# Opening and tail reordered, and the first seven tiles of x loaded from SyncE's queue

## What was changed

The seven loads of x (tiles 0 to 6) are issued by SyncE right after the constants; GpSimd issues weights alone, the v piece in two halves with a semaphore each. TensorE's opening has a new order: half projections of v first, transposes of tiles 0 to 6 into the three banks that attention uses later (`take_early`), tile 6's qb and qa ahead of the first scores, g0 to g3 between the attention steps. ScalarE, VectorE and GpSimd have matching orders, with the tables' exponentials cut into parts. The gains multiplied into W_pg come later and in two parts. In the tail some steps of ScalarE and VectorE change places. The work itself is the same. The diff, cut to its core:

```diff
+    early_banks = Banks(3)
     bank_of = banks.bank
+    psum = ps_mm + [ps_s[:, 0:512], ps_s[:, 512:1024], ps_o]
...
+            def take_early(key, *let_go):
+                i, before = early_banks.take(key, let_go)
+                bank_of[key] = 5 + i
+                for s_, n_ in before:
+                    pe.wait_ge(s_, n_)
+                early_banks.ended(key)
+                return psum[5 + i]
+
+            def early_free(*which):
+
+                for i in which:
+                    for s_, n_ in early_banks.let_go[i]:
+                        pe.wait_ge(s_, n_)
...
-                    if t <= 5:
+                    if t <= 6:
                         pe.wait_ge(ld_win[ri], 16)
                     if t == 6 and not early:
                         pe.wait_ge(d_m2, 1)
                     elif t <= 7:
                         pe.wait_ge(d_xT, t + 1)
                     bank_free = take_lazily((nm, t), *freed(nm, t))
+                elif nm == "v" and t < 3:
+                    pe.wait_ge(ld_v2, 16)
...
+                    if c == 3 and nm == "v" and t < 7 and hi == 8:
+                        pe.wait_ge(ld_v2, 16)
...
-                bank = take(("xt", t), (d_xT, t + 1)).bitcast(BF16)
+                bank = (take_early if t < 7 else take)(("xt", t), (d_xT, t + 1)).bitcast(BF16)
...
             x_tr(0); x_tr(1)
-            inproj(0, "v"); inproj(1, "v")
-            x_tr(2); x_tr(3)
-            inproj(2, "v"); inproj(3, "v")
-            x_tr(4); x_tr(5)
-            inproj(4, "v"); inproj(5, "v")
-            inproj(0, "k"); inproj(1, "k"); inproj(2, "k")
+            inproj(0, "v", 0, 4); inproj(1, "v", 0, 4)
+            x_tr(2)
+            inproj(2, "v", 0, 4)
+            inproj(0, "v", 4, 8); inproj(1, "v", 4, 8); inproj(2, "v", 4, 8)
+            x_tr(3)
+            inproj(3, "v", 0, 4)
+            x_tr(4)
+            inproj(3, "v", 4, 8)
+            inproj(4, "v")
+            inproj(0, "k"); inproj(1, "k")
+            x_tr(5)
+            inproj(2, "k"); inproj(3, "k")
+            inproj(4, "k", 0, 4)
             k_tr(0)
-            inproj(3, "k")
+            inproj(4, "k", 4, 8)
+            inproj(5, "v", 0, 4)
             k_tr(1)
+            inproj(5, "v", 4, 8)
+            k_tr(2)
+            inproj(5, "k")
+            k_tr(3)
             inproj(3, "a")
-            inproj(4, "k")
-            k_tr(2)
-            inproj(4, "a")
-            inproj(5, "k")
-            k_tr(3); a_tr(3)
-            inproj(5, "a")
+            x_tr(6)
+            inproj(4, "a"); inproj(5, "a")
             k_tr(4)
-            inproj(4, "qb")
-            a_tr(4)
-            inproj(5, "qb")
-            k_tr(5); a_tr(5)
+            inproj(4, "qb", 0, 4)
+            a_tr(3)
+            inproj(4, "qb", 4, 8)
+            k_tr(5); a_tr(4)
+            inproj(5, "qb", 0, 4)
+            a_tr(5)
+            inproj(5, "qb", 4, 8)
+            inproj(6, "qb", early=True)
+            inproj(4, "qa", 0, 4)
             q_tr(4, "qb")
-            inproj(4, "qa")
+            inproj(4, "qa", 4, 8)
+            inproj(5, "qa")
             q_tr(5, "qb")
-            x_tr(6)
-            inproj(5, "qa")
+            inproj(6, "qa", early=True)
+            inproj(4, "za", 0, 4)
             q_tr(4, "qa")
-            q_k_there(4, 0); scores(4, 0)
-            inproj(4, "za", 0, 4)
-            q_tr(5, "qa")
+            inproj(4, "za", 4, 8)
+            q_k_there(4, 0); early_free(0, 1); scores(4, 0)
+            inproj(5, "za", 0, 4)
             q_k_there(4, 1); scores(4, 1)
-            inproj(4, "za", 4, 8)
-            pv(4, "A", 0, [0])
+            inproj(5, "za", 4, 8)
+            early_free(2); pv(4, "A", 0, [0])
             q_k_there(4, 2); scores(4, 2)
...
-            xs(0); xs(1); xs(2); xs(3)
-            v_out(0); v_out(1)
-            xs(4)
-            v_out(2); v_out(3)
+            xs(0); xs(1); xs(2)
+            v_out(0); v_out(1); v_out(2)
+            xs(3); xs(4)
+            v_out(3); v_out(4)
...
-            tables()
+            ka_out(3); kb_out(5)
+            ka_out(4)
             sq(4, "qb")
-            kb_out(4); ka_out(4)
+            ka_out(5)
             sq(5, "qb")
-            kb_out(5); ka_out(5)
+            sq(6, "qb")
+            tables_a(0, 0, 4)
             q_out(4, "qb")
             sq(4, "qa")
+            tables_a(0, 4, 8)
+            sq(5, "qa")
             q_out(5, "qb")
...
             v_out(SM)
+            e(t, 2)
             sq(SM, "k")
-            e(t, 2)
             e(t, 3)
             sq(SM, "a"); va_out(SM)
+            e(t, 4)
             h_cast(t - 1); h_sum(t - 1)
-            e(t, 4)
             sq(SM, "qa")
             e(t, 5)
             kb_out(SM); ka_out(SM)
+            e(t, 6)
             sq(SM, "qb")
-            e(t, 6)
             act.mul(skbT, skbT, gcol[:, 2:3])._wait_ge(tr_sk, 16 * 4).then_inc(a_kb, 1)
...
             norm(SM, "a"); a_keep(SM)
             ss(SM, "qa")
             h_sum(t - 1)
+            em(t, 2)
             norm(SM, "qa")
-            em(t, 2)
+            em(t, 3)
             ss(SM, "qb")
             norm(SM, "qb")
-            em(t, 3)
...
-            gow(t, 0); gow(t, 1)
             s_em(0)
             s_em(1)
+            gow(t, 0); gow(t, 1)
+            on(SM, 0, slice(0, 64))
             gob(t, 0); merge(t, 0); gob(t, 1); merge(t, 1)
-            on(SM, 0, slice(0, 64))
             on(SM, 1, slice(0, 64))
...
+            def v_load(c0, c1, s_):
+                i = PIDX["v"]
+                pool.dma_start(out=W_in[i][:, c0:c1, :].rearrange("p c n -> p (c n)"),
+                               in_=w_in[i][:, c0 * 512:c1 * 512]).then_inc(s_, 16)
...
-            pool.dma_start(out=ident[:], in_=identd).then_inc(ld_ident, 16)
-            xh_load(0); xh_load(1)
-            w_load("v")
-            xh_load(2); xh_load(3)
-            x_load(4); x_load(5)
             pool.memset(mhalf[:], -0.5).then_inc(p_con, 1)
             pool.memset(xcon[:, 0:1], 1.0 / 1024.0)
             pool.memset(xcon[:, 1:2], 4.0 / 1024.0)
             pool.memset(xcon[:, 2:3], 64 * EPS / 1024.0).then_inc(p_con, 1)
+            pool.dma_start(out=ident[:], in_=identd).then_inc(ld_ident, 16)
+            v_load(0, 4, ld_win[PIDX["v"]])
+            v_load(4, 8, ld_v2)
             w_load("k")
+            w_load("a")
             pool.memset(vb.rearrange("p s h e -> p (s h) e")[:, :, 64:65], 1.0)
             pool.memset(va.rearrange("p s h e -> p (s h) e")[:, :, 64:65], 1.0).then_inc(p_con, 1)
-            w_load("a")
+            w_load("qb")
             rx(0)
+            w_load("qa")
+            rx(1)
             pool.dma_start(out=stage[:, 0:2304], in_=tabd).then_inc(ld_tab, 16)
-            rx(1)
-            w_load("qb")
-            x_load(6)
-            rx(2); rx(3)
-            w_load("qa")
+            rx(2)
+            w_load("za")
+            rx(3)
+            w_load("zb")
+            rx(4)
+            w_load("g0")
+            rs(0, "k")
+            rs(1, "k"); rs(2, "k")
+            rx(5)
+            rs(3, "k"); rs(4, "k")
+            rs(3, "a")
+            rs(5, "k")
+            rs(4, "a"); rs(5, "a")
+            w_load("g1")
+            rx(6)
+            w_load("g2")
+            rs(4, "qb")
+            rs(5, "qb")
+            w_load("g3")
+            rs(6, "qb")
+            rs(4, "qa")
             pool.dma_start(out=t1[:], in_=xm[3 * 128:4 * 128, :]).then_inc(ld_x7, 16)
-            rx(4); rx(5)
-            w_load("za"); w_load("zb")
-            rs(0, "k")
-            w_load("g0")
-            rs(1, "k")
-            rs(2, "k")
-            w_load("g1")
-            rs(3, "k")
-            rs(3, "a")
-            rs(4, "k")
-            w_load("g2")
-            rs(4, "a")
-            rs(5, "k")
-            w_load("g3")
-            rs(5, "a")
-            rs(4, "qb")
+            rs(5, "qa")
             rows(W_ow, w_ow, 0, 4, ld_ow)
-            rs(5, "qb")
-            rs(4, "qa")
-            rx(6)
+            rs(6, "qa")
             p_load(4); p_load(5)
-            rs(5, "qa")
             pool.wait_ge(m_xt, 7)
             rows(W_ob, w_ob, 0, 4, ld_ob)
-            cut(4)
-            gated(4, 0); gated(4, 1)
...
             sp.dma_start(out=cons[:], in_=consd).then_inc(ld_cons, 16)
+            for t in range(M0):
+                sp.dma_start(out=X_of(t), in_=xh[t * 128:(t + 1) * 128, :]).then_inc(ld_xh[t], 16)
+            for t in range(M0, 7):
+                sp.dma_start(out=xball[:, t % 3, :], in_=xm[(t - M0) * 128:(t - M0 + 1) * 128, :]).then_inc(ld_xe[t % 3], 16)
             z_turn(6, 0)
```

More of the change, by code:

```diff
@@ L319, in x_tr @@
                 i.then_inc(m_xt, 1)
-                banks.ended(("xt", t))
+                if t >= 7:
+                    banks.ended(("xt", t))
             def k_tr(t):
-                bank = take(("tk", t), (a_kb, nkv(t))).bitcast(BF16)
```

(191 more changed lines are left out.)

93 lines of the change are left out of this document (41 added, 52 removed).

## What the kernel has to compute

```python
u = rms_norm(h, g_in) @ w_in          # 1024 -> qa ka va za qb kb vb zb ga gb
# A: 8 q heads, 2 kv heads, own 64-row chunk + 2 before, distance penalty, sinks
# B: 8 heads, own chunk + 8 before, learned bias by clipped distance
oa, ob = band_attention(qa, ka, va), band_attention(qb, kb, vb)
branch_a = (oa * silu(za)) @ w_o_win
branch_b = (ob * silu(zb)) @ w_o_band
h = h + (sigmoid(ga) * branch_a + sigmoid(gb) * branch_b) @ w_out
gate = sigmoid(rms_norm(h, g_ple) @ w_ple_gate)
return h + gate * (p @ w_ple)
```

## Where the time went without the edit

| | |
|---|---|
| time, median of 3 (lowest, highest) | 1267.62 us (1264.73, 1295.23) |
| time of the profiled execution | 1268.78 us |
| its span on the slowest core (all cores) | 1267.2 us (1253.4 to 1267.2) |
| TensorE busy | 1178.8 us, 93% |
| VectorE busy | 726.5 us, 57% |
| ScalarE busy | 639.6 us, 50% |
| GpSimd busy | 470.4 us, 37% |
| mean granted TensorE clock, slowest core | 0.974 |
| TensorE in the chain that ended last | 84% |

### Profiler output for the unedited kernel

One profiled execution on the slowest core, in us unless ns is written; L12 is line 12 of the kernel. 1 busy time (PEld: TensorE's weight loads), 2 busy tenths in 40 slices (PEclk: granted clock), 3 DMA queues, 4 the chain that ended last, 5 costly groups with the idle time before them and its releaser, 6 DMA issues.

```text
span 1267.2 us, 24062 instructions; the slowest of 8 cores (1253.4 to 1267.2 us)
## 1 busy us (share of the span) xinstructions
PE 1178.8 (93%) x8216; PEld 569.0 (45%) x8216; DVE 726.5 (57%) x1491; ACT 639.6 (50%) x983; POOL 470.4 (37%) x517
## 2 busy tenths in 40 slices
PE   4777888999999999999999999999999999998677
PEld 2333444444444444444444444444444444443333
DVE  3444454555666566666556556665666666665444
ACT  3454344555555555555555555555555555554332
POOL 3533122334443344444333344433444443334420
PEclk9888999999999999999999999999999999999978
DMA  9999104333333333333333333333333333432730
GB/s 194 202 168 163 18 3 102 82 76 75 69 77 67 77 83 83 79 75 79 78 83 83 75 76 69 77 66 77 83 83 79 75 79 94 99 92 64 113 95 26
DMA packets 177750, 108.82 MB, mean 86 GB/s; under 512 B 155808, under 2 KB 161056, under 8 KB 175424
## 3 DMA queue, kind: packets, MB, share of 16 engines
q1 hardware_dynamic: 159520, 73.17, 23.6%
q0 software_dynamic: 18112, 34.12, 16.9%
HBM read 80.83 MB, written 21.50 MB: 81 GB/s over the span
## 4 chain that ended last, share of the span: by engine, by line
PE 84%; DVE 4%; issue 4%; POOL 3%; DMA 2%; ACT 2%; SPq 1%; DVEq 0%; ACTq 0%; POOLq 0%
PE psmm L302 46%; PE psmm L440 25%; PE pso L419 4%; PE pss L387 4%; PE psmm L457 2%; POOL st L1735 2%; PE pss L378 1%; DMA W_in<-w_in 1%; DVE st L1258 1%; DMA y<-xb 1%; ACT ET L992 1%; ACT scr L935 1%; PE psmm L851 1%; DVE qkn L1289 0%; PE psmm L698 0%
## 5 line engine op out<-in xcount | busy, mean ns | idle before, releaser
L302 PE MATMUL psmm<-W_in,xT 128*128 128x512 bf16 (+1 forms) x2776 | 648.7, 375 | 8.2 <-DVE qkn L1289 6.3
L302 PEld LDWEIGHTS psmm<-W_in,xT 128*128 128x128 bf16 x2776 | 246.1, 99 | 259.5 <-issue 24.4
L992 ACT ACTIVATE ET<-pss 128x1024 bf16<-128x1024 f32 x213 | 217.3, 1020 | 145.3 <-PE pss L387 122.1
L1735 POOL TENSOR_TENSOR st<-st,mhalf 128x8 f32<-128x8 f32 (+1 forms) x137 | 193.4, 1416 | 46.8 <-DVE st L1262 43.7
L1006 ACT ACTIVATE tg<-psmm,st 128x512 bf16<-128x512 f32 x128 | 87.9, 687 | 192.7 <-PE psmm L302 192.7
L1746 POOL TENSOR_TENSOR zs<-ont,zs 128x256 bf16<-128x256 f32 x126 | 84.0, 667 | 199.8 <-DVE ont L1357 199.8
L1331 DVE TENSOR_TENSOR ET<-ET,tabAs 128x1024 bf16<-128x1024 bf16 x64 | 44.0, 688 | 129.6 <-ACT ET L992 129.6
L440 PE MATMUL psmm<-W_pg,actT 128*128 128x512 bf16 x512 | 117.4, 383 | 0.0
L440 PE MATMUL psmm<-W_out,actT 128*128 128x512 bf16 x512 | 116.4, 380 | 0.5 <-DVE actT L1436 0.4
L935 ACT ACTIVATE scr<-psmm 128x512 f32<-128x512 f32 (+1 forms) x137 | 70.8, 518 | 73.0 <-PE psmm L302 65.8
L1419 DVE SCALAR_TENSOR_TENSOR psmm<-t1t,psmm 128x512 f32<-128x512 f32 x64 | 41.7, 693 | 103.6 <-PE psmm L457 103.6
(11 more groups left out here) (185 smaller groups left out, 1343.4 us busy)
## 6 DMA issues: line engine op xcount, KB each, us to landing
y<-xb SPq DMA_DIRECT2D x32, 512.0 KB, 2.9
xb<-xm SPq DMA_DIRECT2D x29, 512.0 KB, 3.7
W_in<-w_in POOLq DMA_DIRECT2D x10, 1024.0 KB, 29.8
xT<-xmT POOLq DMA_DIRECT2D x28, 256.0 KB, 3.9
W_out<-xh POOLq DMA_DIRECT2D x4, 512.0 KB, 10.9
pT<-pmT POOLq DMA_DIRECT2D x32, 64.0 KB, 2.4
W_out<-w_out POOLq DMA_DIRECT2D x2, 1024.0 KB, 13.0
W_pg<-w_pg POOLq DMA_DIRECT2D x2, 1024.0 KB, 12.2
```

What stands on the lines that cost most here:

```text
L302: i = pe.matmul(bank[:, 0:w], xa[:, c * 128:(c + 1) * 128], W_in[ri][:, c, :], start=(c == 0), stop=(c == 7))
L992: act.activation(out=E[:], in_=ps_s[:], func=AF.Exp)._wait_ge(m_sc, g).then_inc(a_e, 1)
L1735: pool.tensor_tensor(out=st[:, o + 26 + c:o + 26 + c + nh], in0=st[:, o + c:o + c + nh], in1=mhalf[:, 0:nh], op=ALU.pow)._wait_ge(rdy, n_( ...
```

## Timing with the edit

Faster: a run takes 3.2% less time than it did.

The changed kernel takes 0.9684 of the time before, with a 95% interval of 0.9661 to 0.9707. Of 1267.6 us that is 1227.6 us, a gain of 40 us (1267.6 x 0.0316).

The account below looks back on a forecast made before the run. TensorE was taken to bound the kernel, its middle loop unchanged, so gains come only in opening and tail: 7 + 8 + 2.5 + 3.5 = 21 us, giving 1247 us, range 1231 to 1264 us.

Parts of the forecast that it names:

- The start: Opening: first projection begins near 10 us instead of 17.57, behind one tile of x and half the v piece; 7 us gained.
- The filled waits: From 50 to 100 us: half of TensorE's 16.2 us idle in normalisation chains is filled with other projections; 8 us gained.
- The clock: From 50 to 100 us: granted clock of 0.73 and 0.82 costs 7.6 us; a third comes back, 2.5 us.
- The tail: Tail: swaps put masks and exponentials ahead of side work, easing waits of 7.7 and 6.1 us on VectorE; 3.5 us gained.
- The other side: Opening: transfer engines are full, so k and qb weights land later and reordered work waits at low clock; 1275 us.

## Looking back

### Why the prediction was wrong

The prediction was 1247 us, a gain of 21 us, with 1231 to 1264 us as its range. The measured time is 0.9684 of 1267.6 us, that is 1227.6 us, a gain of 40 us. The direction was right, and so was the largest cause, waits for normalisation that get filled with other matmuls; the gain was taken at half its size, and the time lies below the range. The steps that failed are the sizes of those filled waits and of the clock that comes back with them, which were counted over 50 us only; the tail was also taken too small, and the start too large.

**Main cause.** The new order of the opening is the main cause: put alone into the kernel before, with x left between the weights and the tail left as it was, it gave 0.9765 of the time before (0.9750 to 0.9781), 29.8 of the 40 us. The tail's order is worth some 10 us more (with the old tail put back the changed kernel took 0.9764, 0.9745 to 0.9783). The queue that carries x is worth next to nothing beside them: with x put back between the weights the changed kernel took 0.9700 (0.9675 to 0.9726), against 0.9684 (0.9661 to 0.9707), and in the traces its loop began 1.4 us later. The gain in the opening is 32.6 us on the slowest cores, of which 20.3 us are idle time and 12.3 us are clock; as the mean of eight cores it is 29.6 us.

**The start: 7 us given, 2.8 us measured.** The prediction had the first projection near 10 us instead of 17.57, since only one tile of x and half of the v weights would have to land. It came at 14.76 us. The step failed in the bytes. It counted on half of those that came first before; but with x on its own queue nearly four tiles of it (2.01 MB) had been moved by then, and 2.74 MB in all, against 2.83 MB by the first projection before. With x back between the weights only 1.89 MB came first, and even so the first projection started at 13.23 us, since almost nothing moves in the first 2 us and the bytes come slowly at first (143 GB/s on average up to there). Nor was this term a gain by itself: that kernel began its projections 1.5 us earlier than the changed one and its loop 1.4 us later (means of eight cores).

**The filled waits: 8 us given, 17.6 us measured.** The prediction took the 16.2 us that TensorE was idle between 50 and 100 us and gave back half. There idle time went to 5.4 us, so 10.9 us came back and not 8. And the prediction counted only that stretch. From 100 us to the loop TensorE was idle for 12.8 us before and for 7.6 us after. There the gates' projections, which had stood in a row, now stand between the attention steps; that this is the reason was not tested by itself. Those 5.2 us were in no term of the sum, nor were the 1.5 us ahead of 50 us. (The opening's idle time fell by 20.3 us; 2.7 us of it lie ahead of the first projection and belong to the start.) The prediction had the gates' projections among the chains of normalisation; what stands there now is tile 6's q projections and tile 4's za. With tile 6's two q projections moved back out of the normalisation stage the kernel took 4 us more, and its loop began 4.9 us later.

**The clock: 2.5 us given, 12.3 us measured.** The prediction kept the waits and the clock as two terms and gave back a third of what the clock cost between 50 and 100 us, 7.6 us by its own sum. But the low clock came with those waits. With the gaps closed, it was granted 1.00 instead of 0.73 and 0.82, so by that sum all 7.6 us came back, and more behind it. With tile 6's two q projections taken out of the normalisation stage again, TensorE waited 2.16 us instead of 0.43 in front of one transpose; on three of the eight cores, the slowest among them, the twelve matmuls after it then took 4.44 us instead of 2.75, and on the other five they did not. This term was mis-sized most, by a factor of five on the slowest cores; as the mean of eight cores the busy time of the opening fell by 8.8 us. The Trainium skill, in TensorE: Matmul & The Clock Gate, section Part 1: The HAM clock gate, says that "the default state is throttled, and activity releases the throttle"; by it the clock belongs to the waits and is no term of its own, and the trace agrees, with 1.00 in all five stretches from 50 us on up to 175 us. Not every wait costs clock, though: from 125 to 150 us the changed kernel is idle for 5.5 us, in four waits or more, at 1.00, and it falls to 0.86 in the stretch after 175 us, where one wait of 4.7 us stands.

**The tail: 3.5 us given, 8.8 us measured in the trace and 10 us by undoing it.** The mechanism named, masks and exponentials ahead of side work, was right: the wait for masked exponentials fell from 4.8 to 1.4 us in the tail (the 6.1 us that the prediction went by take in 1.3 us of the loop). The other wait it named, 7.7 us for the sample tile's k, stayed at 7.7 us. The size was off for the reason of the opening: idle time fell by 5.0 us (28.8 to 23.7) and busy time by 3.7 us (62.4 to 58.7) at a higher clock, and the prediction gave the tail no clock at all. With the old order put back into the tail both returned: 28.7 us idle and 25.8 us at the lower clock level, against 23.3 and 19.6 us (means of eight cores).

**The other side.** The feared loss, x and weights in each other's way, is real, only not here. With x on SyncE's queue and the old order of work the kernel took 1.0103 of the time before (1.0071 to 1.0136), 13 us more, or 11 us without one run in which the clock of two cores read 0.81 for 160 us. Tile 3 came at 25.73 us instead of 19.83, and on the six cores with no such clock the loop began 11.5 us later, 5.5 us by idle time and 6.1 us by busy time. The new order did not lose by that queue. That this is because it takes the tiles one at a time, in halves of the v projection, is likely but was not tested by itself.

**The slowest core.** The metric also gained from evenness, which the sum had left out. Before, the loop began between 200.3 and 207.3 us on the eight cores; after, between 172.8 and 175.1 us. That is 3 us of the 32.6, and it is clock: with the same program the cores of the kernel before stood at the lower clock level for 13.7 us (cores 0 and 7) to 30.7 us (core 2, the slowest) ahead of the loop, those of the changed one for 0 or 3.4 us. A kernel of eight cores is as late as its unluckiest opening.

### What to carry to other kernels

Where the clock is low because TensorE keeps stopping, count a stretch's idle time and its lost clock together, and take them over the whole stage, from the first wait to the point where the engine is full, not over its worst part. In the opening here 20.8 us of idle time took 8.8 us of busy time with them (means of eight cores). When the transfer engines are full, a second DMA queue mostly changes who waits, so order the loads by first use, and count every load that is let in at the same time among the bytes that come first. To find out which part of a large reordering pays, put single parts back into the changed kernel and one part alone into the old one: when both sums agree, as here (0.9765 alone, and 0.970 and 0.9764 with the other parts undone), the split can be trusted. Where the intervals of two times overlap, ask the traces of all cores when a stage begins: two pairs of kernels with the same opening began their loops within 0.1 and 0.8 us of each other, so a shift of 4.9 us is clear.

### What was not expected of the hardware

- A change that is harmless in one order of work costs 1% in another. Loading x from a second queue cost 11 to 13 us in the old order; in the new one it made no difference to the kernel's time that can be measured, and the loop began 1.4 and 2.1 us earlier by it in the traces.
- The same wait does not cost the same clock on every core. One of 2.16 us, at the same place of the same program on all eight cores, was followed by the lower clock on three of them and by none on five.
- The granted clock has read 0.81 on two cores of a die for 160 us, while the other two of that die stood at 1.00 and at the lower level only.
- The first sixteen projections of the kernel before take 6.24 us and sixteen of the same shape a little later 3.61 us, although the granted clock reads 1.00 for 0 to 25 us. At the higher of the two levels (1.2 and 2.4 GHz) sixteen should take the shorter time, so in the first microseconds the clock column of the windows can't be taken at its word; the length of the matmuls tells.
